# Strassen's algorithm for eight pairs of units of an up projection, on eight NeuronCores

**Profiler page.** One profiled execution on the slowest core, in us unless ns is written; L12 is line 12 of the kernel. 1 busy time (PEld: TensorE's weight loads), 2 busy tenths in 40 slices (PEclk: granted clock), 3 DMA queues, 4 the chain that ended last, 5 costly groups with the idle time before them and its releaser, 6 DMA issues.

```text
span 891.1 us, 12705 instructions; the slowest of 8 cores (881.5 to 891.1 us)
## 1 busy us (share of the span) xinstructions
PE 858.5 (96%) x5370; PEld 732.3 (82%) x5370; DVE 536.7 (60%) x604; ACT 449.7 (50%) x492; POOL 54.7 (6%) x38
## 2 busy tenths in 40 slices
PE   7999999999999999999999798999999999899995
PEld 7999999999999999999878675666666666666663
DVE  4654344444443234335688957787758788578784
ACT  6424222222222222225878647766676766486672
POOL 0000000000000001001006512000020000200000
PEclk9999999999999999999999999888888888798898
DMA  8322222222111222217535609999999999999800
GB/s 255 131 96 95 95 96 95 96 95 96 65 66 66 98 98 83 96 49 267 163 133 180 225 8 317 337 343 345 333 338 346 346 336 335 347 306 327 311 1 14
DMA packets 26284, 165.40 MB, mean 186 GB/s; under 512 B 3693, under 2 KB 4589, under 8 KB 8948
## 3 DMA queue, kind: packets, MB, share of 16 engines
q1 hardware_dynamic: 25652, 163.55, 54.3%
q10 hardware_dynamic: 576, 1.05, 0.5%
HBM read 163.20 MB, written 1.39 MB: 185 GB/s over the span
## 4 chain that ended last, share of the span: by engine, by line
PE 89%; issue 3%; ACT 2%; DVE 2%; POOL 2%; DMA 1%; SPq 0%; DVEq 0%; ACTq 0%; POOLq 0%
PE ps L1255 45%; PE ps L1274 26%; PE ps L1538 12%; DMA resid<-in_x 1%; DVE w_low L354 1%; POOL w_low L354 1%; ACT w_high L460 1%; PE ps L1614 1%; PE ps L1566 1%; PE ps L1318 0%; POOL gate L1191 0%; PE ps L1493 0%; PE ps L1462 0%; PE ps L1475 0%; DVE resid_tok L1091 0%
## 5 line engine op out<-in xcount | busy, mean ns | idle before, releaser
L354 DVE TENSOR_TENSOR w_low<-raw,w_high 128x2048 fp32r<-128x2048 f32 (+3 forms) x71 | 149.8, 2114 | 80.1 <-ACT w_high L460 43.2
L460 ACT ACTIVATE w_high<-raw 128x2048 fp32r<-128x2048 f32 (+3 forms) x76 | 133.5, 1758 | 106.4 <-PE ps L1255 57.4
L460 ACT ACTIVATE w_high<-raw_more 128x2048 fp32r<-128x2048 f32 x78 | 149.9, 1921 | 73.0 <-PE ps L1274 27.4
L354 DVE TENSOR_TENSOR w_low<-raw_more,w_high 128x2048 fp32r<-128x2048 f32 x76 | 173.6, 2286 | 17.4 <-ACT w_high L460 16.4
L1255 PE MATMUL ps<-x_high,w_high 128*128 128x264 f32 x736 | 150.6, 286 | 0.2 <-ACT mixer L574 0.2
L1255 PE MATMUL ps<-x_low,w_high 128*128 128x264 f32 x736 | 150.3, 285 | 0.0
L1255 PEld LDWEIGHTS ps<-x_low,w_high 128*128 128x128 f32 x736 | 115.3, 190 | 0.0
L1274 PE MATMUL ps<-w_high,tok_high 128*90 128x512 f32 x264 | 114.0, 432 | 0.7 <-DVE tok_low L1115 0.7
L1255 PEld LDWEIGHTS ps<-x_high,w_high 128*128 128x128 f32 x736 | 114.1, 189 | 0.4 <-ACT mixer L574 0.3
L1274 PE MATMUL ps<-w_high,tok_low 128*90 128x512 f32 x264 | 112.4, 426 | 0.0
L1255 PE MATMUL ps<-x_high,w_low 128*128 128x264 f32 x768 | 97.7, 285 | 0.0
(11 more groups left out here) (261 smaller groups left out, 1090.9 us busy)
## 6 DMA issues: line engine op xcount, KB each, us to landing
raw_more<-in_w_up SPq DMA_DIRECT2D x52, 1024.0 KB, 22.9
raw<-in_w_up SPq DMA_DIRECT2D x35, 1024.0 KB, 5.2
raw_more<-in_w_dn SPq DMA_DIRECT2D x26, 1024.0 KB, 22.7
raw<-in_w_dn SPq DMA_DIRECT2D x16, 704.0 KB, 4.1
raw<-in_w_dn SPq DMA_DIRECT2D x7, 1024.0 KB, 22.7
raw<-in_w_out SPq DMA_DIRECT2D x4, 1024.0 KB, 5.1
tail<-in_pool_in SPq DMA_DIRECT2D x1, 2816.5 KB, 30.9
resid<-in_x SPq DMA_DIRECT2D x4, 528.0 KB, 11.2
```

The source lines that it names most:

```text
L354: ops.tensor_tensor(w_low[:, n % 2, 0:w], raw(n), w_high[:, n % 2, 0:w], ALU.subtract) \
L460: a.activation(w_high[:, n % 2, 0:unit_width(n)], raw(n), ACT.Copy).then_inc(high_done, 1)
```

**Timings so far.**

| what | value |
|---|---|
| time of the kernel, median of 2 runs | 901.79 us (891.82 and 911.77) |
| time of the profiled execution | 892.84 us |
| its span on the slowest core | 891.1 us |
| its spans on all cores | 881.5 to 891.1 us |
| TensorE matmul busy | 858.5 us (96%) |
| VectorE busy | 536.7 us (60%) |
| ScalarE busy | 449.7 us (50%) |
| GpSimd busy | 54.7 us (6%) |
| mean granted TensorE clock, die 0 and die 1 | 0.934 and 0.946 |

**Computes.**

```python
def rms_norm(x, g):
    xf = x.astype(jnp.float32)
    y = xf * lax.rsqrt(jnp.mean(xf * xf, axis=-1, keepdims=True) + RMS_EPS)
    return (y * g.astype(jnp.float32)).astype(x.dtype)

def swiglu(u, wg, wu, wd):
    return (jax.nn.silu(u @ wg) * (u @ wu)) @ wd
...
        hp = hp + 0.5 * swiglu(rms_norm(hp, norm_ffn1[l]), ffn1_wg[l], ffn1_wu[l], ffn1_wd[l])
```

**Change tried.** Sixteen of the 22 units (after six plain ones) are taken in eight pairs. The two units of a pair form a 2 x 2 block matrix (four m-blocks by eight k-blocks of 128), the input another (low and high rows by left and right half of the columns), and their product is computed in the Winograd form of Strassen's algorithm: seven block products of 24 matmuls (128 x 264) in place of eight. The weight operands of four products are sums of quarters (S1 to S4, 1,024 columns each): VectorE makes S2, S3 and S4, and S1 is made by a transfer that POOL issues and that adds one half of a unit from HBM to the other half in SBUF. The sums of the input blocks (t1 to t4) are made once, from an input already multiplied by the root. High and low parts now have a ring of three slots of 1,024 columns. VectorE adds the seven products up from PSUM; ScalarE copies the first. The residual is overwritten by the parts of the input sums and loaded again before the down projection. Several semaphores are merged into two counters without a change of order (not shown). The host packs the weights of a pair as the blocks need them.

```diff
-U_DN1 = FC
+PLAIN = 6
+PAIRS = (FC - PLAIN) // 2
+PRODUCTS = 7
+P1, P6, P7, P4, P5, P2, P3 = range(PRODUCTS)
+X_SUM, U3_SUM, C21_SUM, C22_SUM, U4_SUM, C11_SUM, C12_SUM = range(1, PRODUCTS + 1)
+READ_BY = {P6: X_SUM, P7: U3_SUM, P4: C21_SUM, P5: U4_SUM, P2: C11_SUM, P3: C12_SUM}
+W_S3, W_S2, W_S4 = W_SUMS = range(1, 4)
+SLICE = UNIT // 2
+U_DN1 = PLAIN + PAIRS * PRODUCTS
...
+def first_of_pair(s):
+
+    slot = s % 2 * 2
+    freed = product(s - 2, P2) if s >= 2 else 3 + slot
+    return slot, PLAIN // 3 + s // 2 + 1, freed
+
+
+def second_of_pair(s):
+
+    return 1, PLAIN // 3 + s + 1, product(s - 1, P5) if s else 4
...
+        b_of = {P7: t3, P5: t1, P1: b11, P4: t4, P6: t2, P2: b21, P3: b22}
...
+        def share(w, n):
+
+            if not PLAIN <= n < U_DN1:
+                return w[:, n % 2, 0:unit_width(n)]
+            at = (n - PLAIN + 1) % 3
+            return w[:, at // 2, at % 2 * SLICE:(at % 2 + 1) * SLICE]
+
+        def kept_sum(s, p):
+
+            return first_sum if s == 0 and p == P7 else w_kept[:]
...
+            def load_of_pair(which, s):
+                slot, _, freed = which(s)
+                wait_low(sync, freed)
+                sync.dma_start(raw3[:, slot], d["w_up1"][PLAIN + 2 * s + (which is second_of_pair)]) \
+                    .then_inc(weights_in[slot], 16)
+
+            for n in range(2, PLAIN):
+                load(n)
+            load_of_pair(first_of_pair, 0)
+            for i in range(PAIRS):
+                load_of_pair(second_of_pair, i)
+                if i < PAIRS - 1:
+                    load_of_pair(first_of_pair, i + 1)
+            for n in range(U_DN1, U_DN1 + RAW_FIRST):
+                load(n)
+            for k in range(4):
+                if k == 0:
+                    sync.wait_ge(unit_used, product(PAIRS - 1, P7) + 1)
+                sync.dma_start(resid[:, 2 * k:2 * k + 2], d["x"][:, 2 * k:2 * k + 2]).then_inc(resid_in[k], 16)
...
+                high_part(product(i, P4))
+                if i:
+                    hidden_high_1(PLAIN + 2 * i - 2, PLAIN + 2 * i)
+                p1_copy(i)
+                if i == 0:
+                    b_high_part(P2)
+                act.wait_ge(s["s1_in"], 16 * (i + 1))
+                high_part(product(i, P5))
+                if i == 0:
+                    b_high_part(P3)
+                high_part(product(i, P2))
+                act.wait_ge(s["w_summed"], len(W_SUMS) * i + W_S4)
+                high_part(product(i, P3))
+                if more:
+                    slot, count, _ = first_of_pair(i + 1)
+                    act.wait_ge(weights_in[slot], 16 * count)
+                    high_part(product(i + 1, P1))
+                silu_of_pair(i, False)
+                hidden_high_1(PLAIN + 2 * i + 1, PLAIN + 2 * i + 1)
...
+            def w_sum(out, a, b, op):
+                v.tensor_tensor(out, a, b, op).then_inc(s["w_summed"], 1)
+
+            def s3(i):
+
+                first_weights_in(i)
+                slot, count, _ = second_of_pair(i)
+                dve.wait_ge(weights_in[slot], 16 * count)
+                if i:
+                    wait_low(dve, product(i - 1, P3))
+                w_sum(kept_sum(i, P7), pair_raw(first_of_pair(i)[0], 0), pair_raw(slot, 0), ALU.subtract)
+
+            def s2(i):
+                dve.wait_ge(s["w_summed"], len(W_SUMS) * i + W_S3)
+                wait_low(dve, product(i, P1))
+                w_sum(pair_raw(first_of_pair(i)[0], 0), pair_raw(second_of_pair(i)[0], 1), kept_sum(i, P7), ALU.subtract)
+
+            def s4(i):
+                dve.wait_ge(s["w_summed"], len(W_SUMS) * i + W_S2)
+                wait_low(dve, product(i, P7))
+                first = first_of_pair(i)[0]
+                w_sum(kept_sum(i, P3), pair_raw(first, 1), pair_raw(first, 0), ALU.subtract)
...
+                if f in (1, 2):
+                    for c in range(4 * f - 4, 4 * f):
+                        last = normed(c)
+                    last.then_inc(s["b_ready"], 1)
+                if f == LB_TURN:
+                    lower_bounds()
+                if f == 2:
+                    dve.wait_ge(s["b_ready"], 2)
+                    v.tensor_tensor(t3, b22, b12, ALU.subtract).then_inc(s["b_ready"], 1)
+                    v.tensor_tensor(t1, b12, b11, ALU.subtract).then_inc(s["b_ready"], 1)
+                if f == 3:
+                    dve.wait_ge(s["b_ready"], 4)
+                    v.tensor_tensor(t2, b22, t1, ALU.subtract).then_inc(s["b_ready"], 1)
+                    dve.wait_ge(s["b_ready"], 5)
+                    v.tensor_tensor(t4, b21, t2, ALU.subtract).then_inc(s["b_ready"], 1)
+                    b_low_part(P1)
+                    b_low_part(P6)
+                    s3(0)
+                if f == 4:
+                    low_part(dve, v, product(0, P1))
+                    b_low_part(P7)
+                    s2(0)
+                    b_low_part(P4)
+                    b_low_part(P5)
...
+            def bank_sum(i, p, out, kept):
+                v.tensor_tensor(out, kept, pair(product_bank(i, p)), ALU.add).then_inc(s["post_done"], 1)
...
+                low_part(dve, v, product(i, P7))
+                if i:
+                    hidden_of_pair(i - 1, True)
+                low_part(dve, v, product(i, P4))
+                if i:
+                    hidden_low_1(PLAIN + 2 * i - 2, PLAIN + 2 * i)
+                s4(i)
+                dve.wait_ge(s["p1_copied"], i + 1)
+                dve.wait_ge(unit_used, product(i, P6) + 1)
+                if i:
+                    dve.wait_ge(s["post_done"], PRODUCTS * i)
+                bank_sum(i, P6, split(u_kept), split(p1_kept))
+                low_part(dve, v, product(i, P5))
+                if i == 0:
+                    b_low_part(P2)
+                dve.wait_ge(unit_used, product(i, P7) + 1)
+                dve.wait_ge(s["post_done"], PRODUCTS * i + X_SUM)
+                bank_sum(i, P7, split(u3_kept), split(u_kept))
+                low_part(dve, v, product(i, P2))
+                if i == 0:
+                    b_low_part(P3)
+                dve.wait_ge(unit_used, product(i, P4) + 1)
+                dve.wait_ge(s["post_done"], PRODUCTS * i + U3_SUM)
+                if i:
+                    dve.wait_ge(s["hid_low_done"], PLAIN + 2 * i)
+                low_part(dve, v, product(i, P3))
+                bank_sum(i, P4, c_half(0), split(u3_kept))
+                if more:
+                    s3(i + 1)
+                dve.wait_ge(unit_used, product(i, P5) + 1)
+                bank_sum(i, P5, c_half(1), split(u3_kept))
+                bank_sum(i, P5, split(u_kept), split(u_kept))
+                if more:
+                    low_part(dve, v, product(i + 1, P1))
+                hidden_of_pair(i, False)
+                if more:
+                    s2(i + 1)
+                hidden_low_1(PLAIN + 2 * i + 1, PLAIN + 2 * i + 1)
+                low_part(dve, v, product(i + 1, P6) if more else U_DN1)
+                dve.wait_ge(unit_used, product(i, P2) + 1)
+                dve.wait_ge(s["hid_low_done"], PLAIN + 2 * i + 1)
+                bank_sum(i, P2, c_half(0), split(p1_kept))
+                dve.wait_ge(unit_used, product(i, P3) + 1)
+                dve.wait_ge(s["post_done"], PRODUCTS * i + U4_SUM)
+                bank_sum(i, P3, c_half(1), split(u_kept))
+            hidden_of_pair(PAIRS - 1, True)
+            hidden_low_1(FC - 2, FC)
+            low_part(dve, v, U_DN1 + 1)
...
+                pool.wait_ge(s["w_summed"], len(W_SUMS) * i + W_S3)
+                g.dma_start(pair_raw(second_of_pair(i)[0], 0), d["w_up1"][PLAIN + 2 * i + 1][:, SLICE:UNIT], accum_op=ALU.add) \
+                    .then_inc(s["s1_in"], 16)
...
-            for f in range(2, FC):
+            for f in range(2, PLAIN):
                 pe.wait_ge(s["un_done"], f - 1)
                 column_unit(f, [4 * (f % 2), 4 * (f % 2) + 2], x_parts)
+
+            def block_product(i, p):
+
+                def products(w, parts, first, last):
+                    w = by_row(w)
+                    for k in range(DC // 2):
+                        for m in range(2):
+                            for j in range(parts):
+                                ins = mm(ps[:, product_bank(i, p) + m, 0:HALF], w[:, m, k], b_parts[p][:, j, k],
+                                         start=(first and k == 0 and j == 0), stop=(last and k == DC // 2 - 1))
+                    return ins
+                if i == 0:
+                    pe.wait_ge(s["b_low"], p + 1)
+                unit(product(i, p), lambda w: products(w, 2, True, False), lambda w: products(w, 1, False, True))
```

More of the change, by code:

```diff
@@ L117, in raw_slot @@
     if RAW_EARLY <= r < RAW_EARLY + RAW_FIRST:
-        slot = (U_FFN[0] + r) % RAW_FIRST
-        before = len(range(slot, U_FFN[0], RAW_FIRST))
+        slot = (U_FFN[0] - U_DN1 + r) % RAW_FIRST
+        before = LOADS_UP[slot] + len(range(slot, U_FFN[0] - U_DN1, RAW_FIRST))
```

(64 more changed lines are left out.)

179 lines of the change are left out of this document (127 added, 52 removed).

**Predicted.** The prediction took TensorE to bound the first network's up projection: 23.2 us of matmuls saved, less 8 us lost mainly to VectorE's pace in the pairs, net 15 us, from 892 to 877 us, range 866 to 892.

**Effect.** Faster: a run takes 1.1% less time than it did.

The changed kernel takes 884.12 us (median of nine runs), the kernel before 892.78 us (median of eight on the same chip). The ratio of the undisturbed runs is 0.9886, with a 95% interval of 0.9869 to 0.9902: 1.1% faster, or some 10 us, which is clear of the noise and under 2%. The prediction was 877 us with a range of 866 to 892 us, so the time lies in the range, and 7 us above the likeliest value. Some runs of every kernel on all eight cores are disturbed; the ratios leave them out, the medians don't.

A forecast was written before the change was run, and what follows sets the result against it.

The forecast's parts named there:

- What is saved: Up projection of the first network: eight pairs drop 192 matmuls of 0.121 us, 23.2 us, all on the path.
- The preparation of the block sums in units 1 to 4 fits into idle time.: VectorE in the plain units before the pairs: making the input's block sums was claimed to fit into idle time.
- Its period is some 21.2 us: VectorE's time per pair, with a good 1 us waiting for the second unit's load, against 20.3 us for TensorE's matmuls.
- The second product of a pair, 1 to 2 us: In the pairs, this product waits for a fresh weight sum and its high part, costing another 1 to 2 us.
- POOL's adding transfers: In the pairs: landing over 13 us late or slowing VectorE; 4 us more per pair, about 909 us; slower by over 2%: 0.06.
- The sum: Whole kernel: 23.2 us saved less 8 us lost, net 15 us, from 892 to 877 us.

**Why the prediction was right in its range and 7 us too low in its middle.**

The main cause of the outcome: of the 23.8 us that Strassen's pairs save on TensorE, 8.7 us are lost in the first pair, because VectorE comes to it late. The kernel in which only the order of VectorE's preparation was changed, with all its work kept, had a first pair of 24.2 us and not 29.0 us (mean of the cores), and took 856.0 us where the changed kernel takes 861.7 us on a chip of the same clock. Their ratios to the kernel before, each on its own chip, are 0.976 (0.9704 to 0.9815) and 0.9856 (0.9839 to 0.9873). So the order accounts for more than half of the 8.7 us; the rest stays open.

- **What is saved.** The prediction took 192 matmuls of 0.121 us, 23.2 us, all on the path. Right, and 0.6 us too little: the units before take 11.69 us each, the best pairs 20.4 us, so eight pairs save 187.0 - 163.2 = 23.8 us.
- **"The preparation of the block sums in units 1 to 4 fits into idle time."** This is the step that failed. The idle time was there in sum, 6.7 us in a unit, but only 4.1 us of it (the wait for TensorE's results) could be used as the work was ordered. The rest lay in pieces of 1.9 and 0.7 us in which VectorE, in its own order, waits for ScalarE to finish a high part, and the new work was put behind them and not in them. VectorE reached the results of unit 4 7.6 us after the unit had ended (80.79 and 73.2 us), and the low part of the second product (P6) 9.1 us after the first (P1) had begun. TensorE waited 0.8 us ahead of P1, 1.5 and 3.5 us in P6 and 0.2 to 1.1 us ahead of the third product (P7). Moving the same operations into the gaps of 1.9 us brought VectorE forward by 4 us, took away the wait ahead of P1 and shortened the first pair by 4.8 us.
- **What hangs on it: the clock.** The prediction had no term for it. Behind the waits the granted clock stood at 0.50 (1.2 GHz) for 3.4 us on some cores and 6.8 us on others. With TensorE given 14 idle matmuls in its longest wait, the clock stayed at 1.00 and the first pair took 27.4 us on every core instead of 27.9 to 30.1 us: 0.5 to 2.7 us. Of the mean gain of 1.7 us two thirds were missing again in the later pairs, which took 1.1 us more in the profiled execution.
- **"Its period is some 21.2 us", and 0.9 us lost in each later pair, 5 to 6 us in all.** The mechanism was right, the size too large. The second unit's load does free the first weight sum only 4.7 to 4.9 us after its slot is free, and on the best core VectorE waits 1.3 us there. But its 21 operations take 18.2 us and not 19.8 us: starts of back-to-back operations stand 1.14 us apart (1,024 columns) and 0.62 us (528), while I added up 1.2 and 0.70 us, the time of one as the trace gives it (1.22 and 0.70). With 1.3 us for the load and 0.5 us for a high part, that is 20.0 us, just under TensorE's 20.4. A load of up to 5.0 us therefore costs nothing (0.1 us at most, in 170 pairs of six profiled executions), and slower ones do, 1.6 us in the mean where they took over 6.5 us. Pairs 2 to 8 lost 2.0 us in the mean of the cores and 4.4 us at most. Of the 2.0 us, 0.9 us do not come from loads: on four cores the granted clock fell to 0.81 for a time, and on the slowest core that is the whole loss of 2.7 us, as TensorE waited for nothing there. The Trainium skill ("Vector Engine (DVE) Microarchitecture Reference", section "5.2 Measured stream behaviour on trn2") gives 1.0417 ns per column and some 75 ns per instruction after queue overlap. An estimate from that is 1.14 and 0.63 us, and the trace agrees, with 1.14 and 0.62 us between starts. The prediction's own sum had two slips: 12 and 7.7 us make 19.7 us and not 19.8, and with 1.2 us of waiting (4.9 - 3.7) the period is 21.0 us at most, not 21.2.
- **The second product of a pair, 1 to 2 us.** The place was right (P6's high part); it cost time in the first pair and behind slow loads, where one wait measured 1.70 us, and nothing in the pairs of 20.4 us.
- **POOL's adding transfers.** They were the strongest way to a slower kernel. They land after 5.5 us, not over 13 us, and with them left out the first pair stayed at 29.4 us and the seven others at 143.7 us, 0.4 us less.
- **The sum.** I took 8 us off, for the wrong stretch: 6 to 8 us for the pairs' steady pace and nothing for their start. The traces have it the other way round, 8.7 us in the first pair and 2.0 us in the others. That the time fell into the range all the same is in part luck: a loss that I did not foresee stood in for one that hardly came. The slowest core lost 9.5 us at the start and 2.7 us later, and came out 11.5 us ahead in the stage. Its span is 10.1 us under that of the slowest core before, a different one: it begins the first pair 3.3 us later than that core began the same unit (87.4 and 84.1 us), and wins 1.9 us in the stages behind. Most of the 3.3 us is the spread of the cores: in the mean of the eight, the stage starts 0.6 us later than before (85.8 and 85.2 us), and the span falls by 12.5 us (886.0 to 873.5).

What stays open: the 3.8 us (24.2 - 20.4) that the first pair still costs with the preparation in the gaps were not tried apart. They contain P6's and P7's waits (1.46 and 1.09 us) and, on four cores, 3.4 us of the half clock, which makes their first pair 24.8 to 25.0 us where the four others have 23.5 us. Nor was it tried why some loads of 1 MB take 6 to 7.5 us, and what lowers the clock to 0.81.

**What to carry to other kernels.**

When work is added to an engine that is half idle, count where its idle time lies: an engine works in its own order, and idle time behind a wait for another engine can be used only by operations put ahead of that wait. Look at the join between two stages as a stretch of its own, since the sums for each side say nothing of how late an engine arrives there. And add up an engine's load from the distance of starts, not from the mean of one: here the means made 18.2 us of work look like 19.8, the difference between a loop that sets the pace and one that doesn't.

**What the runs showed of the hardware that I had not expected.**

- In the changed kernel, behind two waits of 1.5 and 3.5 us with sixteen matmuls between them, the granted clock fell to 0.50 for 3.4 or 6.8 us, on all eight cores; with one wait of 1.5 us and one of 1.1 us (preparation in the gaps) it fell on four cores, and on the four others it did not. The cost is paid after the wait, not in it.
- On cores 2 and 3 of the first chip the granted clock dropped to 0.81 for 4 to 5 us in each of pairs 2 to 7, at the same times on both, which made them 20.8 to 20.9 us; cores 0 and 1 of the same die kept 1.00. On cores 4 and 5 it dropped once, for 15.2 us, from 6 us before the end of the first pair, and their second pair took 21.4 us. The first window is of core 3, the second of core 6 in the same stretch:

```profile
151.00:154.00 3.00, 3.00 (x25) 3.00 (x24) 1.25 (x3) 1.06 (x1) 0.00 (x0) 0.81 0.99 401
```

```profile
151.00:154.00 3.00, 3.00 (x27) 3.00 (x27) 3.00 (x5) 0.81 (x2) 0.01 (x1) 1.00 0.66 104
```

The third and fourth are of core 5 in its long dip and of core 6 beside it: 106 matmuls in 14 us and not 117, so a matmul took some 10% longer there, and not 23% (1 / 0.81).

```profile
109.00:123.00 14.00, 14.00 (x106) 14.00 (x105) 13.49 (x17) 7.00 (x9) 0.87 (x1) 0.81 0.45 104
```

```profile
109.00:123.00 14.00, 14.00 (x117) 14.00 (x117) 13.48 (x17) 7.97 (x10) 0.87 (x1) 1.00 0.24 47
```

The Trainium skill ("TensorE: Matmul & The Clock Gate", section "Seeing it yourself") tells of a limiter that takes the whole die to 13/16 of the clock under dense matmuls. The level agrees with the 0.81 here; that on each die two cores show it and two don't does not. The dips cost 2.7 us on the slowest core, in the mean 0.45 us in six pairs. The kernel before had none in this stretch, and on the two other chips no profiled execution had any.
- On the cores with the fastest loads, 512 KB landed 3.9 to 4.3 us after the issue, 1 MB after 4.8 us: halving it saved 0.5 to 0.9 us.
